# Splitting mix blocks during the last value slices, and two output slices side by side

### What does this kernel compute?

```python
h = rms_norm(x, norm1_g)
proj = h @ w_in                                  # [pool 512 | q 512 | k 512 | v 512]
pool_y = pool_mixer(u, ...)                      # four blocks of 128 columns
o = attend(rope(q), rope(k), v, lam)             # 4 heads: softmax 1 - lam * softmax 2, times v
attn_y = rms_norm(o, subln_g) * (1 - lam_init)   # four blocks of 128 columns
x = x + concatenate([pool_y, attn_y]) @ w_out    # 8 blocks of 128 rows of w_out
x = x + conv_ffn(rms_norm(x, norm2_g))
```

### What was edited?

The last two value slices of head 3 (columns 344 to 687 and 688 to 1031) run interleaved, the first four blocks ahead of the second; after each block of the second, `values_part` counts up, and ScalarE may overwrite that block. ScalarE and VectorE split blocks 0, 1, 2 in head 2's last step, and 3, 4, 6, 5 in head 3's step `s=0`. The first two output slices run side by side, block by block (six matmuls each), in the order 0, 1, 2, 3, 4, 6, 5; 30 of their 42 matmuls stand between the transposes of `s=0`. Block 2 is loaded before the sample query is spread, and GpSimd issues head 3's first four page loads after the sums of squares of head 2's last outputs.

```diff
-FILL_OUT = [18, 66, 66, 74, 66, 74, 66, 54]
+FILL_OUT = [30, 60, 60, 74, 66, 74, 66, 54]
+CHUNK_ORDER = (0, 1, 2, 3, 4, 6, 5)
...
+            def in_two(l, n, banks):
+                lead = KC // 2
+                first = [(NT - 2, k) for k in range(lead)]
+                both = [(t, k + d) for k in range(KC - lead) for t, d in ((NT - 2, lead), (NT - 1, 0))]
+                to = {}
+                unit_ready(l, n)
+                for t, k in first + both + [(NT - 1, k) for k in range(KC - lead, KC)]:
+                    if k == 0:
+                        to[t] = claim(pe, ("g", l, n, t), next(banks))
+                    for m, (w, x) in enumerate(((w_hi, act_hi), (w_lo, act_hi), (w_hi, act_lo))):
+                        ins = pe.matmul(bank[:, to[t], 0:TW], w_of(w, l, n, k), x[:, k, cols(t)], ...)
...
+                        elif t == NT - 1 and m == 2:
+                            ins.then_inc(values_part, 1)
+                        yield
+            def out_two(l, banks):
+                to = [(t, claim(pe, ("g", l, U_O, t), next(banks))) for t in range(2)]
+                unit_ready(l, U_O)
+                for n, c in enumerate(CHUNK_ORDER):
+                    pe.wait_ge(chunk_lo, l * (CHUNKS + 1) + n + 1)
+                    for t, b in to:
...
@@ TensorE, the steps of a head
                         take(fill, part)
+                        if final and s == 0:
+                            take(fill, 6)
+                            turn_p(it, s, 1)
+                            take(fill, 6)
+                            turn_v(it, 0, 6)
+                            take(fill, 6)
+                            turn_out(it - 1, QT_N - 1)
+                            take(fill, 6)
+                            turn_v(it, 1, 7)
+                            take(fill, 6)
+                            small_v(it)
+                            turn_out(it - 1, QT_N)
+                            weigh(it, s)
+                            continue
@@ SyncE, loads
                     if h == N_HEADS - 2:
                         load_chunk(l, 3)
                         load_chunk(l, 4)
+                        load_q(h + 3)
                     spread_q(it + 1)
-                    load_q(h + 3)
+                    if h < N_HEADS - 2:
+                        load_q(h + 3)
@@ GpSimd
                             rms(it - 1, QT_N)
+                            if final:
+                                for n in range(4):
+                                    load(it, n)
...
-                            for n in range(4):
-                                load(it + 1, n)
+                            if h < N_HEADS - 2:
+                                for n in range(4):
+                                    load(it + 1, n)
@@ ScalarE
             def chunk_high(l, c):
-                if c == 0:
-                    unit_used(act, l, U_V(N_HEADS - 1))
+                act.wait_ge(values_part, l * (KC - 1) + c + 1)
...
+                        if h == N_HEADS - 2 and s == 7:
+                            chunk_high(l, 0)
                         if final and s == 0:
-                            chunk_high(l, 0)
+                            chunk_high(l, 3)
                         if s >= 1:
                             take_out(it, s - 1)
...
+                        if final and s == 0:
+                            chunk_high(l, 4)
                         if s == 0:
                             take_small_v(it)
                             if h:
                                 take_out(it - 1, QT_N)
                             if final:
-                                for c in range(1, CHUNKS + 1):
-                                    chunk_high(l, c)
+                                chunk_high(l, 6)
+                                chunk_high(l, 5)
...
+                        if h == N_HEADS - 2 and s == 7:
+                            chunk_high(l, 1)
+                            chunk_high(l, 2)
                         if s == 7:
                             if not final:
                                 take_small_k(it + 1)
...
+                            if h == N_HEADS - 2 and s == 7:
+                                take_v(it + 1, NT - 2)
+                                take_v(it + 1, NT - 1)
@@ VectorE
+                        if h == N_HEADS - 2 and s == 7:
+                            chunk_low(l, 0)
+                        if final and s == 0:
+                            take_v(it, 0)
+                            chunk_low(l, 3)
                         if follows:
                             combine(*after)
+                        if h == N_HEADS - 2 and s == 7:
+                            chunk_low(l, 1)
+                            chunk_low(l, 2)
...
                         if final and s == 0:
-                            for c in range(CHUNKS + 1):
+                            for c in (4, 6, 5):
                                 chunk_low(l, c)
```

More of the change, by code:

```diff
@@ L99, in slices_in @@
         a += 2 * third(s, counts)
+    if counts is FILL_OUT and size == SLICE_OUT:
+        a, b = (n if n >= 2 * size else 0 for n in (a, b))
     return range(a // size, b // size)
@@ L289, in hybrid_decoder_kernel @@
         chunk_hi, chunk_lo = sem("chunk_hi_done"), sem("chunk_lo_done")
+        values_part = sem("values_part")
         chunk_in = [sem(f"chunk{c}_landed") for c in range(RAW_CHUNKS, CHUNKS)]
@@ L574, in in_slice @@
                         yield
+            def in_two(l, n, banks):
[8 more added lines that the diff above has]
+                    for m, (w, x) in enumerate(((w_hi, act_hi), (w_lo, act_hi), (w_hi, act_lo))):
+                        ins = pe.matmul(bank[:, to[t], 0:TW], w_of(w, l, n, k), x[:, k, cols(t)],
+                                        start=(k == 0 and m == 0), stop=(k == KC - 1 and m == 2))
+                        if k == KC - 1 and m == 2:
+                            ins.then_inc(bank_full[to[t]], 1)
+                        elif t == NT - 1 and m == 2:
[7 more added lines that the diff above has]
+                    for t, b in to:
+                        for a, (w, x) in enumerate(((w_hi, act_hi), (w_lo, act_hi), (w_hi, act_lo))):
+                            ins = pe.matmul(bank[:, b, 0:TW], w_of(w, l, U_O, c), x[:, c, cols(t)],
+                                            start=(n == 0 and a == 0), stop=(n == CHUNKS and a == 2))
+                            if n == CHUNKS and a == 2:
+                                ins.then_inc(bank_full[b], 1)
+                            yield
             def out_slice(l, m, t, b):
@@ L580, in out_slice @@
                 for c in range(KC - 1):
-                    if m == 0 and t == 0:
-                        pe.wait_ge(chunk_hi, l * (CHUNKS + 1) + c + 1)
-                        pe.wait_ge(chunk_lo, l * (CHUNKS + 1) + c + 1)
                     for a, (w, x) in enumerate(((w_hi, act_hi), (w_lo, act_hi), (w_hi, act_lo))):
@@ L597, in slices @@
                 for kind, n, t in items:
+                    if t is None:
+                        yield from in_two(l, n, banks) if kind == "in" else out_two(l, banks)
+                        continue
                     yield from (in_slice if kind == "in" else out_slice)(l, n, t, next(banks))
@@ L815, in _ @@
                     if final:
-                        fill = slices(l, [("out", m, t) for m in range(KC) for t in range(NT)], banks)
+                        items = [("out", m, t) for m in range(KC) for t in range(NT)]
+                        fill = slices(l, [("out", 0, None)] + items[2:], banks)
                         counts = FILL_OUT
                     else:
-                        fill = slices(l, [("in", u(h + 1), t) for u in (U_K, U_Q, U_V) for t in range(NT)], banks)
+                        items = [("in", u(h + 1), t) for u in (U_K, U_Q, U_V) for t in range(NT)]
+                        if h == N_HEADS - 2:
+                            items[7:] = [("in", U_V(h + 1), None)]
+                        fill = slices(l, items, banks)
                         counts = FILL
@@ L881, in _ @@
                             sample_values(it, 1)
-                        if final and s == 0:
-                            weigh(it, s)
                         take(fill, left)
@@ L888, in _ @@
                             sample_out(it, next(banks))
-                        if not (final and s == 0):
-                            weigh(it, s)
+                        weigh(it, s)
                 it = l * N_HEADS + N_HEADS - 1
@@ L1088, in raw_taken @@
                 if CHUNK_AT <= n < CHUNK_AT + RAW_CHUNKS:
-                    sp.wait_ge(chunk_lo, l * (CHUNKS + 1) + n - CHUNK_AT + 1)
+                    sp.wait_ge(chunk_lo, l * (CHUNKS + 1) + CHUNK_ORDER.index(n - CHUNK_AT) + 1)
                 else:
@@ L1781, in _ @@
                             for n in slices_in(s, FILL, SLICE, 0):
-                                (take_k, take_q, take_v)[n // NT](it + 1, n % NT)
```

(16 more changed lines are left out.)

### What did one profiled run look like?

One profiled execution on the slowest core, in us unless ns is written; L12 is line 12 of the kernel. 1 busy time (PEld: TensorE's weight loads), 2 busy tenths in 40 slices (PEclk: granted clock), 3 DMA queues, 4 the chain that ended last, 5 costly groups with the idle time before them and its releaser, 6 DMA issues.

```text
span 2455.2 us, 39844 instructions
## 1 busy us (share of the span) xinstructions
PE 2393.9 (98%) x16278; PEld 2303.0 (94%) x16278; DVE 1264.3 (51%) x1732; ACT 721.0 (29%) x1366; POOL 814.4 (33%) x554
## 2 busy tenths in 40 slices
PE   7999989999999999999999999899999999999998
PEld 7988879999999999999998888798999999999998
DVE  7766664564344434444575666537444443444345
ACT  5244442422211111222333444425212122112122
POOL 2177754222222222212233667622221222222221
PEclk9999999999999999999999999999999999999999
DMA  4365653211111111111123656430111111111111
GB/s 161 108 197 181 195 180 108 73 44 52 43 45 49 46 49 43 43 43 52 65 74 132 191 165 216 160 98 27 61 48 38 52 52 43 50 44 51 43 43 70
DMA packets 78746, 210.86 MB, mean 86 GB/s; under 512 B 8923, under 2 KB 30195, under 8 KB 78369
## 3 DMA queue, kind: packets, MB, share of 16 engines
q1 hardware_dynamic: 58000, 141.03, 17.8%
q0 software_dynamic: 18496, 67.58, 8.3%
q10 hardware_dynamic: 2144, 0.79, 0.2%
HBM read 181.35 MB, written 20.01 MB: 82 GB/s over the span
## 4 chain that ended last, share of the span: by engine, by line
PE 80%; POOL 6%; DVE 6%; issue 5%; ACT 2%; DMA 1%; SPq 0%; POOLq 0%; DVEq 0%; ACTq 0%
PE bank L931 37%; PE bank L952 18%; PE bank L570 7%; PE bank L585 5%; POOL arena L1388 2%; PE bank L1002 2%; POOL arena L1380 2%; POOL w_lo L1342 1%; PE bank L644 1%; DVE parts_b L2239 1%; PE bank L977 1%; PE bank L669 1%; DVE act_lo L2033 1%; PE bank L748 1%; DVE arena L2043 1%
## 5 line engine op out<-in xcount | busy, mean ns | idle before, releaser
L1467 POOL TENSOR_TENSOR w_lo<-w_raw,w_hi 128x1024 fp32r<-128x1024 f32 x120 | 311.2, 2601 | 1043.3 <-ACT w_hi L1841 1043.3
L931 PE MATMUL bank<-act_hi,w_hi 128*128 128x344 f32 x1968 | 422.1, 323 | 1.4 <-POOL w_lo L1467 1.4
L931 PE MATMUL bank<-act_hi,w_lo 128*128 128x344 f32 x1968 | 417.0, 320 | 0.0
L931 PE MATMUL bank<-act_lo,w_hi 128*128 128x344 f32 x1968 | 415.4, 319 | 0.0
L931 PEld LDWEIGHTS bank<-act_hi,w_hi 128*128 128x128 f32 x1968 | 328.8, 188 | 5.5 <-POOL w_lo L1467 2.1
L931 PEld LDWEIGHTS bank<-act_hi,w_lo 128*128 128x128 f32 x1968 | 332.5, 189 | 0.0
L931 PEld LDWEIGHTS bank<-act_lo,w_hi 128*128 128x128 f32 x1968 | 328.2, 188 | 0.0
L1841 ACT ACTIVATE w_hi<-w_raw 128x1024 fp32r<-128x1024 f32 x126 | 131.3, 1059 | 596.3 <-PE bank L931 273.7
L2440 DVE TENSOR_TENSOR resid<-bank,resid 128x1032 f32<-128x1032 f32 x160 | 197.1, 1232 | 200.8 <-PE bank L952 200.8
L570 PE MATMUL bank<-act_hi,w_hi 128*128 128x344 f32 x672 | 224.1, 333 | 0.2 <-ACT arena L1689 0.2
L570 PE MATMUL bank<-act_hi,w_lo 128*128 128x344 f32 x672 | 221.9, 330 | 0.0
(11 more groups left out here) (266 smaller groups left out, 4485.1 us busy)
## 6 DMA issues: line engine op xcount, KB each, us to landing
w_raw<-in_w_up SPq DMA_DIRECT2D x88, 512.0 KB, 3.5
w_raw<-in_w_down SPq DMA_DIRECT2D x44, 512.0 KB, 3.5
w_raw<-in_w_in SPq DMA_DIRECT2D x32, 512.0 KB, 4.4
out<-arena SPq DMA_DIRECT2D x22, 512.0 KB, 3.5
arena<-arena SPq DMA_DIRECT2D x64, 129.0 KB, 2.4
w_raw<-in_w_out SPq DMA_DIRECT2D x16, 448.0 KB, 5.0
mix_spill<-arena SPq DMA_DIRECT2D x12, 516.0 KB, 3.4
arena<-in_x_prompt SPq DMA_DIRECT2D x8, 512.0 KB, 10.3
```

What stands on the lines that cost most here:

```text
L931: ins = pe.matmul(grp(u[0])[:, t, :], w_of(w, l, n, k), x[:, k, cols(t)], start=(k == 0 and n_ == 0), stop=(k == KC - 1 and n_ == 2))
L1467: pool.tensor_tensor(w_lo[:, slot, :], w_raw[:, r % SLOTS, 0:1024], w_hi[:, slot, :].bitcast(F32), ALU.subtract).then_inc(w_lo_done, 1)
```

### How fast was the old version?

| | |
|---|---|
| Time, median of 3 runs | 2455.41 us (2454.09 to 2455.85) |
| Profiled execution | 2456.99 us, span 2455.2 us |
| TensorE matmul busy | 2393.9 us, 98% |
| VectorE busy | 1264.3 us, 51% |
| ScalarE busy | 721.0 us, 29% |
| GpSimd busy | 814.4 us, 33% |
| Mean granted TensorE clock | 0.993 of full speed |
| TensorE's share of the chain that ended last | 80% |

### What happened to the run time?

Change in run time: +0.26%.

The changed kernel takes 2462.5 us (median of 13 runs, 2459.92 to 2465.57); the kernel before, measured again beside it, 2455.13 us (13 runs, 2452.59 to 2461.71). The ratio is 1.0026 with a 95% interval of 1.0018 to 1.0034: slower by about 6.4 us. The profiled execution took 2463.02 us and has a span of 2461.2 us.

What follows compares the result with a forecast made beforehand. TensorE, busy in 98% of the span, was taken to bound the kernel, so only its few waits could be won. Gains and losses summed to about 1 us worse per layer, 2 us over both: 2457.5 us, range 2450.5 to 2463.5.

Steps and rivals of the forecast that it cites:

- the sum: Per layer: about 4 us won, 1.75 and 1.9 lost, 1 to 2 for blocks 4 and 5; about 1 us worse.
- matmuls moved forward save nothing: Third output slice: twelve matmuls moved forward, 1.9 us, save nothing; it hangs on VectorE's add and waits about 3.5 us.
- the splits ahead of ScalarE's copies: Third head's last step: splits of blocks 0 to 2 and a value copy add 1.5 to 2 us waiting per layer.
- about 4 us per layer won: Around the change: waits for low parts, 2.0 us, and most of that for normalised rows, 1.9 us, removed, at most.
- blocks 4 and 5: Last head's first step: block 4's low part late, block 5 lands later and holds VectorE before the maxima; 1 to 2 us.
- The strongest way to slower: Block 5 lands 3 us later still, shifts the maxima in both layers, ends near 2463 us; slower overall had 0.23.

### Why the time lay in the range, but not at its likeliest place

The forecast was 2457.5 us, 2 us above the kernel before, most likely within 0.2% of it, in a range of 2450.5 to 2463.5 us. Measured were 2462.5 us, slower by 0.26% (0.18 to 0.34%), that is some 6.4 us: inside the range near its upper end, and most of the interval on the side, slower by over 0.2%, that had been given a chance of 0.23. The direction came from the sum; the size of the loss was three times that of the sum.

**The main cause.** The waits that the change removed gave way to others at least as long: where about 4 us per layer were to be won, up to the third output slice, the time got no shorter, and the step ahead of it got 1.4 us longer in each layer. The stretch around the change grew by 6.7 us in both layers together, and it falls into three parts. The third head's last step, where ScalarE and VectorE now split three blocks, took 12.50 us in each layer instead of 11.1 us: 2.8 us. From the weighing that closes it to the start of the third output slice it took 26.00 and 26.70 us instead of 25.57 and 25.30 us: 1.8 us. Behind that start 2.1 us more were lost, 1.6 us of them in layer 0, where the third slice now ran at TensorE's lower clock (granted 0.50); the kernel before had run at that clock in an earlier part of the stretch.

The start of the third slice isn't TensorE's to hasten. The slice needs a PSUM bank that VectorE frees by adding the first slice to the residual. In VectorE's program this add stands behind the maxima of the softmax, a normalisation, and a combine of the two softmaxes that waits for ScalarE's exponentials. In both kernels and both layers the third slice started 5.6 us after the maxima. These started 20.4 and 21.1 us after the closing weighing instead of 20.0 and 19.7 us, in layer 0 behind the split of block 5, in layer 1 behind the scores. TensorE, with twelve matmuls fewer to do and both banks full, waited there 4.22 us in layer 0 and 3.57 us in layer 1, where it had waited 1.66 and 1.68 us.

With nothing changed but the two adds put ahead of the combine, the third slice started 2.7 us earlier in layer 0 and 2.8 us in layer 1, and the changed kernel took 2455.94 instead of 2462.5 us, a gain as large as the loss. But the same move takes the kernel before to 2451.66 us, so the order of the adds is a fault of both kernels and not what the change did. With adds first in both, the change still costs 0.17% (ratios 0.9998 and 0.9981 to the kernel before), some 4 of the 6.4 us; the other 2 us, by which the change would have made this fault worse, are within the noise of the ratios. In the stretch it is 5.4 of 6.7 us. Of these 5.4 us the splits of blocks 0 to 2 account for 2.9 us, by the run that cut them as well; the remaining 2.5 us no run takes apart.

**What was right in size, but not in its reason: matmuls moved forward save nothing.** The forecast said that the twelve matmuls moved ahead, 1.9 us, would be handed back at the third slice, which would wait about 3.5 us. It waited 4.22 and 3.57 us, and with the twelve matmuls put back the kernel took 2461.81 us, the same within the noise. But the wait did not shrink by their 1.9 us: it was 4.23 us in layer 0 and 3.34 us in layer 1. What moved was VectorE's end of it, and the third slice started 1.7 and 2.0 us earlier.

**What was right: the splits ahead of ScalarE's copies.** The forecast had 1.5 to 2 us per layer for the splits of blocks 0 to 2 in the third head's last step. The step became 1.4 us longer in each layer. Splitting only 8 of the 1032 columns of these blocks, and leaving the rest out of the mix, took 1.13 and 1.03 us of the stretch back, and the kernel took 2458.58 us.

**What was wrong: about 4 us per layer won.** The forecast counted the wait for the low parts of the blocks, 2.0 us, and that for the normalised rows, 1.9 us, as removed. The second went, to 0.3 us. The first did not go but doubled, to 4.1 us in layer 0 (from 1.3 to 2.7 us in layer 1): in layer 0 TensorE waited 0.81 us for block 3, 1.92 us for block 4 and 1.33 us for block 5, because blocks 3 and 4 are each split in VectorE's program behind a copy of the values, which waits for TensorE's transposes, and block 5 lands late. The forecast did list blocks 4 and 5, with 1 to 2 us, so that its sum had 0.5 us less waiting for low parts; measured were 2.1 us more in layer 0 and 1.4 us more in layer 1. And it overlooked that two slices side by side claim both banks at once: TensorE waited 1.46 us before the first block in each layer, until 339.98 us in layer 0, while VectorE's normalisation of the sample rows, which by the program frees one of these banks, ended at 339.88 us. That this bank is what it waited for was read from the program and the two times, and not tested by a run of its own.

**What stays open: block 5.** The strongest way to slower was to be a block 5 that lands 3 us later and shifts the maxima in both layers, ending near 2463 us. It did land that late (ScalarE began to split it 18.2 us after the closing weighing instead of 14.9 us), and in layer 0 it held the maxima; in layer 1 they waited for the scores. With block 4's rows, which were there, put in the place of block 5's, the kernel took 2462.56 us, though the stretch was 2.4 us shorter in the execution that was profiled. So some part of the loss may be its, but the measured 2462.5 us came near the 2463 us of this rival by luck, since most of the loss had other causes.

### What carries over to other kernels?

Before work is moved forward to fill gaps, find what ends the next wait behind them: if that is another engine's queue, the moved work saves nothing there, and the order within that queue is the thing to change (two adds moved: 2455.94 instead of 2462.5 us). Try such a repair on the kernel before as well: here it won there too (2451.66 us), and so it did not explain the change. Where a kernel rotates two banks, two accumulations that end together leave none for the engine to go on with; one after the other, the release of the first runs under the second (with the adds moved, the next slice waited 1.46 us in layer 0 in the first case, and not at all in the second). And a wait counted as removed has to be priced together with the waits on the same engines' queues that take its place.

### What did the runs show that was not expected?

TensorE's granted clock fell to the lower of its two levels (0.50, that is 1.2 of 2.4 GHz) once or twice near the change in each layer of every kernel, for some 7 us mostly. The windows of the changed kernel around the third slice, layer 0: length, then busy time and instructions of TensorE, its weight loads, VectorE, ScalarE and GpSimd, then the granted clock, the DMA share and GB/s.

```profile
352.00:362.00 10.00, 4.73 (x32) 3.41 (x31) 6.63 (x10) 4.55 (x10) 5.12 (x4) 0.96 0.50 182
362.00:368.00 6.00, 5.72 (x20) 5.72 (x21) 0.65 (x2) 0.00 (x0) 6.00 (x4) 0.50 0.01 3
368.00:374.00 6.00, 6.00 (x46) 5.74 (x45) 4.39 (x6) 1.57 (x4) 2.80 (x3) 0.99 0.33 89
```

Behind the wait of 4.22 us the matmuls started 0.29 us apart instead of 0.16 us: twenty of them took 5.6 us from the first start to the last, where 0.16 us apart makes 3.0 us. But the long wait is not needed for it. With VectorE's two adds ahead of the combine the same slice waited only 1.46 us, TensorE having worked 5.27 of the 7 us before, and the clock fell all the same. The windows of that kernel:

```profile
352.00:359.00 7.00, 5.27 (x37) 3.95 (x35) 4.12 (x4) 3.58 (x7) 1.59 (x3) 1.00 0.81 272
359.00:360.00 1.00, 0.00 (x0) 0.00 (x0) 1.00 (x4) 1.00 (x3) 1.00 (x1) 0.56 0.00 0
360.00:366.00 6.00, 5.92 (x21) 5.92 (x22) 2.16 (x6) 0.48 (x2) 6.00 (x4) 0.50 0.01 3
```

The kernel before has such a stretch too, earlier, under the weighing that took 3.68 us from 343.63 us:

```profile
340.00:347.00 7.00, 6.09 (x27) 5.21 (x27) 5.69 (x10) 3.99 (x7) 0.14 (x1) 0.52 0.89 313
```

So the change moved this cost more than it added to it: the changed kernel has one such stretch in layer 0, as before, and in layer 1 a second, of about 3 us, behind the third slice's wait of 3.57 us. On which work it falls differs between two layers with the same program, and with it what is lost.
